# The first feed-forward's gate and up products in fourteen half-size pieces, and the modulation columns in quarters

**Trace summary.** One profiled execution on the slowest core, in us unless ns is written; L12 is line 12 of the kernel. 1 busy time (PEld: TensorE's weight loads), 2 busy tenths in 40 slices (PEclk: granted clock), 3 DMA queues, 4 the chain that ended last, 5 costly groups with the idle time before them and its releaser, 6 DMA issues.

```text
span 2764.0 us, 42258 instructions; the slowest of 8 cores (2756.5 to 2764.0 us)
## 1 busy us (share of the span) xinstructions
PE 2570.3 (93%) x14099; PEld 1326.0 (48%) x14099; DVE 1459.0 (53%) x2347; ACT 703.0 (25%) x938; POOL 808.1 (29%) x649
## 2 busy tenths in 40 slices
PE   0489999999999999999669999998999999999999
PEld 0246666666666666445324444443444444444444
DVE  0121566666666666553553555326566665665666
ACT  1343322333322320375440000115111111111110
POOL 1147667676767660002440000000000000000000
PEclk9889999999999999999879999998999999999999
DMA  9999898888898985052214454452544544445443
GB/s 210 180 154 142 133 136 134 135 135 136 131 141 129 142 128 84 16 102 48 35 31 69 69 84 76 78 92 46 92 78 83 91 74 88 88 74 91 84 77 137
DMA packets 76527, 280.23 MB, mean 101 GB/s; under 512 B 8608, under 2 KB 9248, under 8 KB 76064
## 3 DMA queue, kind: packets, MB, share of 16 engines
q0 software_dynamic: 71136, 257.46, 58.2%
q1 hardware_dynamic: 5184, 20.07, 2.1%
HBM read 526.53 MB, written 8.39 MB: 194 GB/s over the span
## 4 chain that ended last, share of the span: by engine, by line
PE 87%; DVE 4%; DMA 3%; issue 2%; ACT 2%; another core or an unknown queue 1%; SPq 0%; POOL 0%; DVEq 0%; ACTq 0%; POOLq 0%
PE ps L431 24%; PE ps L502 18%; PE ps L409 15%; PE ps L512 10%; PE ps L714 8%; PE ps L588 4%; PE ps L718 4%; DMA xT_s<-xT 1%; PE ps L384 1%; DMA ring<-w_gb 1%; DVE xT_s L1063 1%; PE ps L492 1%; PE ps L397 0%; DVE sumA L1259 0%
## 5 line engine op out<-in xcount | busy, mean ns | idle before, releaser
L1063 DVE SCALAR_TENSOR_TENSOR xT_s<-ps,der,xT_s 128x384 f32<-128x384 f32 (+2 forms) x1456 | 884.8, 659 | 260.2 <-PE ps L409 148.1
L431 PE MATMUL ps<-hT,ring 128*128 128x384 bf16 x4128 | 689.5, 326 | 0.0
L431 PEld LDWEIGHTS ps<-hT,ring 128*128 128x128 bf16 x4128 | 403.7, 98 | 266.8 <-issue 1.2
L1375 POOL TENSOR_TENSOR acc<-prod,acc 128x2048 f32<-128x2048 f32 x98 | 443.5, 4526 | 154.0 <-ACT prod L829 153.5
L409 PE MATMUL ps<-act,ring 128*128 128x384 bf16 (+2 forms) x2112 | 366.2, 326 | 0.0
L512 PE MATMUL ps<-act,ring 128*128 128x512 bf16 x1408 | 336.5, 379 | 0.0
L1172 DVE TENSOR_TENSOR act<-sg,ps 128x384 bf16<-128x384 f32 x132 | 73.0, 553 | 430.9 <-PE ps L431 389.4
L409 PEld LDWEIGHTS ps<-act,ring 128*128 128x128 bf16 x2112 | 201.8, 98 | 142.8 <-issue 0.3
L502 PE MATMUL ps<-hT,ring 128*128 128x512 bf16 x1008 | 238.1, 379 | 0.9 <-DVE act L1095 0.9
L714 PE MATMUL ps<-hT,ring 128*128 128x512 bf16 x1024 | 233.1, 381 | 4.5 <-ACT mixedT L947 3.0
L1365 POOL DMA_DIRECT2D ring<-w_f_down x88 | 47.0, 534 | 615.3 <-PE ps L502 479.4
(11 more groups left out here) (138 smaller groups left out, 2021.3 us busy)
## 6 DMA issues: line engine op xcount, KB each, us to landing
ring<-w_f_gu POOLq DMA_DIRECT2D x176, 512.0 KB, 8.0
ring<-w_ada POOLq DMA_DIRECT2D x144, 512.0 KB, 11.1
ring<-w_f_down POOLq DMA_DIRECT2D x88, 512.0 KB, 6.7
xT_s<-xT SPq DMA_DIRECT2D x16, 576.0 KB, 41.5
ring<-w_ga POOLq DMA_DIRECT2D x16, 512.0 KB, 6.2
ring<-w_up POOLq DMA_DIRECT2D x16, 512.0 KB, 6.3
ring<-w_gb POOLq DMA_DIRECT2D x16, 512.0 KB, 6.3
ring<-w_o POOLq DMA_DIRECT2D x16, 512.0 KB, 6.0
```

The costliest lines, as they stand in the source:

```text
L431: o = e.matmul(banks[b][:, 0:n], tiles[part, j][:, kc, :], hT[:, kc, b0:b1], start=kc == 0, stop=kc == 15)
L1063: e.scalar_tensor_tensor(out=xT[:, m, b0:b1], in0=banks[b][:, 0:b1 - b0], scalar=gate_v[gate][:, m:m + 1], in1=xT[:, m, b0:b1], op0=ALU.mu ...
L1375: e.tensor_tensor(out=accb if kc == 15 else acc, in0=prod, in1=acc, op=ALU.add).then_inc(*up("acc", (i, kc)))
```

**Starting point.**

| | before |
|---|---|
| median of 3 runs (lowest to highest) | 2766.87 us (2765.19 to 2832.47) |
| the profiled execution's own time | 2765.51 us |
| its span (slowest core) | 2764.0 us |
| spans of the 8 cores | 2756.5 to 2764.0 us |
| mean granted TensorE clock of a core | 0.977 to 0.978 |
| TensorE (PE) busy | 2570.3 us, 93% |
| VectorE (DVE) busy | 1459.0 us, 53% |
| GpSimd (POOL) busy | 808.1 us, 29% |
| ScalarE (ACT) busy | 703.0 us, 25% |
| chain that ended last | PE 87%, DVE 4%, DMA 3%, issue 2%, ACT 2% |

**Task.**

```python
for l in range(DEPTH):
    mod = (jax.nn.silu(c) @ w_ada[l] + b_ada[l]).reshape(B, 3 * N_SUB, 1, D)

    h = modulate(rms_norm(x, g_ffn1[l]), mod[:, 0], mod[:, 1])
    x = x + 0.5 * mod[:, 2] * swiglu(h, w_ffn1_gu[l], w_ffn1_down[l])

    h = modulate(rms_norm(x, g_mix[l]), mod[:, 3], mod[:, 4])
    z = h @ w_in[l]
    u_pool, q, k, v, ga, gb = jnp.split(z, split_idx, axis=-1)
    y_pool = multiscale_pool(u_pool, pool_mix[l], pool_scale[l]) @ w_pool_up[l]
    y_attn = swa_sink_attention(...) @ w_attn_up[l]
    merged = jax.nn.sigmoid(ga) * y_pool + jax.nn.sigmoid(gb) * y_attn
    x = x + mod[:, 5] * (merged @ w_o[l])

    h = modulate(rms_norm(x, g_ffn2[l]), mod[:, 6], mod[:, 7])
    x = x + 0.5 * mod[:, 8] * swiglu(h, w_ffn2_gu[l], w_ffn2_down[l])
```

**Patch.** In f1, from j = 1 on, gate and up are computed by Strassen's algorithm: K is halved (chunks 0 to 7, 8 to 15), the tokens are halved (576 each), and gate and up are the two columns of the weight matrix. The seven products of 8 matmuls are each cut in two pieces `r` of 288 tokens, so fourteen pieces of 8 matmuls take the place of six sums of 16 on 384 tokens. The vector engine makes four weight sums of 128x1024 bf16 for each j (`f1_sum`), and four token sums once in the start (`token_sums`); ScalarE copies six pieces out of PSUM for each j, and the vector engine adds six others to them. The down products now sum four j in PSUM instead of two and rotate over three banks. In f1 the ring has 8 slots instead of 12, since the token sums lie where four were; 3 more join for its tail, and an eighth in the gates.

The modulation columns are summed in quarters of 512 columns: one ring tile now holds four chunks of one quarter, and ScalarE and GpSimd work on 128x512. Columns 6 and 7 leave f1 and are worked out beside the mixer's gates, eight pieces for each of its 16 column tiles.

```diff
-NSLOT = 12
+NSLOT = 15
 NBASE = 7
-F2X = (9, 10, 11)
+PLACES = {"f1": (11,), "tail": (12, 13, 14), "mix": (), "gates": (7,), "f2": (9, 10, 11)}
+ADA_F1 = (2, 3, 4, 5, 8)
+ADA_MIX = (6, 7)
 GD = 4
 NGD = NJ // GD
+LASTG = NGD - 3
...
+ALLOWED = {"f1": ("f1",), "tail": ("f1", "mix"), "mix": (), "gates": ("mix",), "f2": ("f2",)}
...
+            usable = [s for s in extra if s in PLACES[phase] and phase_of(tag) in ALLOWED[phase]]
+            if usable:
                 s = usable[0]
                 extra.remove(s)
+                if when.get(s, "f1") != phase:
+                    entered[tag] = phase
+                when[s] = phase
...
+    f1h = [sb(f"f1h{k}", (128, 576), F32) for k in (1, 2, 5)]
+    f1s = [sb(f"f1s{k}", (128, 8, 128), BF16) for k in (1, 2, 4)]
+    act = [sb(f"act{i}", (128, TT), BF16) for i in range(8)]
+    sg = [act[6 + i].bitcast(F32)[:, 0:384] for i in range(2)]
+    place_t = place[0]
+    f1t = [sb(f"f1t{k}", (128, 8, 576), BF16) for k in (1, 2, 4)]
+    rstd1 = sb("rstd1", (128, TT), F32, place_t)
+    for i in range(3):
+        ring.append(sb(f"ring{NBASE + 5 + i}", (128, SLOT), BF16, 201664 + 2 * SLOT * i))
+    acc1 = sb("acc1", (128, 4, 128), F32)
+    prod1 = [sb(f"prod1{i}", (128, 4, 128), F32) for i in range(2)]
+    accb1 = sb("accb1", (128, 4, 128), BF16)
+    assert place[0] <= top + 2 * SLOT * 4
+    half0, half1 = slice(0, 576), slice(576, 1152)
+    F11, F12 = hT[:, 0:8, half0], hT[:, 0:8, half1]
+    F21, F22 = hT[:, 8:16, half0], hT[:, 8:16, half1]
+    FT1, FT2, FT4 = f1t
+    FT3 = F12
...
+    FOURTEEN = (("p1", 0, 0), ("p1", 1, 0), ("p5", 0, 0), ("p2", 0, 1), ("p5", 1, 2), ("p2", 1, 1), ("p6", 0, 2),
+                ("p6", 1, 1), ("p3", 0, 2), ("p3", 1, 1), ("p7", 0, 1), ("p7", 1, 1), ("p4", 0, 0), ("p4", 1, 0))
+
+    def tiles_of_step(j):
+
+        if j == 2 * GD:
+            return list(range(GD))
+        return [j - GD - 1] if GD <= j - GD - 1 < GD * (LASTG + 1) else []
+
+    def fourteen(j):
+
+        ts = tiles_of_step(j)
+        ds = [("d", t, 4 * (t % 4) + m, tb) for t in ts for tb in (2, 1, 0) for m in range(4)]
+        for i, (name, r, n) in enumerate(FOURTEEN):
+            yield name, i, r, None
+            yield from ds[:n * len(ts)]
+            ds = ds[n * len(ts):]
...
+    def micros(mods):
+
+        return [(i, q, 4 * t + kk) for i in mods for q in range(4) for t in range(4) for kk in range(4)]
+
+    ADA1 = {}
+    ADA_LATER = {}
+    todo = micros(ADA_F1)
+    for j in range(1, NJ):
+        places = (1, 2, 3, 5, 7, 8, 9, 10, 11, 12) if j < 5 else (1, 3, 5, 7, 9, 10, 11, 12)
+        for i in places:
+            if todo:
+                ADA1[j, i] = todo.pop(0)
+                if ADA1[j, i][2] == 15:
+                    ADA_LATER[j + 1] = ADA1[j, i][0:2]
...
+    ADA2 = {}
+    todo = micros(ADA_MIX)
+    for m in range(NCH):
+        for tb in range(2):
+            for w in range(4):
+                ADA2[m, tb, w] = todo.pop(0)
...
+        def ada_sum(i, q, b, src):
+            key = ("ada", i, q)
+            b, before = K.bank(key, b)
             e.wait_ge(*K.empty(before))
-            e.wait_ge(*at("acc", (i, 15)))
-            for ch in range(NCH):
-                o = e.matmul(banks[7][:, ch:ch + 1], accb[:, ch * 128:(ch + 1) * 128], ones[:, 0:1], start=True, stop=True)
-            o.then_inc(*up("ada", (i, 15)))
+            e.wait_ge(*at("acc", (i, q, 15)))
+            for ch in range(4):
+                o = e.matmul(banks[b][:, ch:ch + 1], src[:, ch, :], ones[:, 0:1], start=True, stop=True)
+            o.then_inc(*up("ada", key))
...
+            def product(j, name, r, w, src, b, first):
+                for kc in range(8):
+                    o = e.matmul(banks[b][:, 0:288], w[:, kc, :], src[:, kc, 288 * r:288 * r + 288], start=first and kc == 0,
+                                 stop=kc == 7, skip_group_check=not first)
+                o.then_inc(*up("pr1", (j, name, r)))
...
+            def turn():
+                n_d[0] += 1
+                return 5 + n_d[0] % 3
+
+            def down(tile, t, m, tb):
+                key = ("f1", t // 4, m, tb)
+                b, before = K.bank(key, turn())
+                b0, b1 = TB1[tb]
+                e.wait_ge(*K.empty(before))
+                for jj in range(GD):
+                    o = e.matmul(banks[b][:, 0:384], tile[:, 512 * jj + 128 * (m % 4):512 * jj + 128 * (m % 4) + 128],
+                                 act[(GD * (t // 4) + jj) % 8][:, b0:b1], start=jj == 0, stop=jj == GD - 1)
+                o.then_inc(*up("dn", key))
...
+                for what, i, r, tb in fourteen(j):
+                    if what == "d":
...
+                    if what == "p1":
+                        if r == 0:
+                            loaded(("f1", "g", j))
+                        b, before = K.bank(("x", j, r), r)
+                        e.wait_ge(*K.empty(before))
+                        product(j, what, r, a[:, 0:8, :], F11, b, True)
+                    elif what == "p5":
+                        b, before = K.bank(("z", j, r), 3 + r)
+                        e.wait_ge(*K.empty(before))
+                        e.wait_ge(*at("ws1", (j, 1)))
+                        if j == 1:
+                            e.wait_ge(*at("ts1", (1, 6)))
+                        product(j, what, r, s1, FT1, b, True)
+                    elif what == "p2":
+                        b, before = K.bank(("y", j, r), 2)
+                        e.wait_ge(*K.empty(before))
+                        product(j, what, r, a[:, 8:16, :], F21, b, True)
+                        if r == 1:
+                            give(("f1", "g", j), "pr1", (j, "p2", 1))
+                    elif what == "p6":
+                        e.wait_ge(*at("cp1", (j, 1, r)))
+                        e.wait_ge(*at("ws1", (j, 2)))
+                        if j == 1:
+                            e.wait_ge(*at("ts1", (2, 6)))
+                        product(j, what, r, s2, FT2, r, False)
+                    elif what == "p3":
+                        e.wait_ge(*at("cp1", (j, 5, r)))
+                        e.wait_ge(*at("ws1", (j, 4)))
+                        product(j, what, r, s4, F22, 3 + r, False)
+                    elif what == "p7":
+                        e.wait_ge(*at("cp1", (j, 2, r)))
+                        e.wait_ge(*at("ws1", (j, 3)))
+                        if j == 1:
+                            e.wait_ge(*at("ts1", (3, 6)))
+                        product(j, what, r, u[:, 0:8, :], FT3, r, False)
                     else:
...
+                        e.wait_ge(*at("cb1", (j, 22, r)))
+                        if j == 1:
+                            e.wait_ge(*at("ts1", (4, 6)))
+                        product(j, what, r, u[:, 8:16, :], FT4, r, False)
+                        if r == 1:
+                            give(("f1", "u", j), "pr1", (j, "p4", 1))
+                    if i == 3 and j in ADA_LATER:
+                        ada_sum(*ADA_LATER[j], turn(), accb1)
+                    ada_at(ADA1.get((j, i)))
...
+                if m >= 2 and mm == 0:
+                    ada_sum(ADA_MIX[(mp - 1) // 4], (mp - 1) % 4, 7, accb2)
...
+                        ada_at(ADA2[m, tb, w])
...
+            i, q, kc = micro
+            tag = ("ada", i, q, kc // 4)
+            s = ring_slot.get(tag, 0)
+            if kc % 4 == 0:
+                e.wait_ge(*at(f"slot{s}", tag))
+            if kc >= 3:
+                e.wait_ge(*at("acc", (i, q, kc - 2)))
+            elif kc == 0 and before is not None:
+                e.wait_ge(*at("acc", (*before, 15)))
+            e.activation(out=prod[kc % 2] if kc else acc, in_=ring[s][:, 512 * (kc % 4):512 * (kc % 4) + 512].rearrange("p (a b) -> p a b", a=4),
+                         func=AF.Copy, scale=scf[:, kc:kc + 1]).then_inc(*up("prod", micro))
...
+            def kept(j, name, i, r, bank, dst):
+                e.wait_ge(*at("pr1", (j, name, r)))
+                e.activation(out=dst[:, 288 * r:288 * r + 288], in_=banks[K.held.get(bank, 0)][:, 0:288],
+                             func=AF.Copy).then_inc(*up("cp1", (j, i, r)))
+
+            h1, h2, h5 = f1h
+            for j in range(1, NJ):
+                for what, i, r, tb in fourteen(j):
+                    if what == "p1":
+                        if j > 1:
+                            e.wait_ge(*at("act", ("f1", j - 1, 0, r)))
+                        kept(j, what, 1, r, ("x", j, r), h1)
+                    elif what == "p5":
+                        if j > 1:
+                            e.wait_ge(*at("act", ("f1", j - 1, 1)))
+                        kept(j, what, 5, r, ("z", j, r), h5)
+                    elif what == "p2":
+                        e.wait_ge(*at("cb1", (j, 11, r)))
+                        e.activation(out=h1[:, 288 * r:288 * r + 288], in_=h1[:, 288 * r:288 * r + 288],
+                                     func=AF.Silu).then_inc(*up("sg", ("f1", j, 0, r)))
```

(187 more changed lines are left out.)

220 lines of the change are left out of this document (130 added, 90 removed).

**Effect.** Run time went up by 1.3%.

The changed kernel takes 2802.53 us (median of 4 runs, 2798.14 to 2843.35) beside 2766.18 us before (2765.19 to 2832.47). The ratio is 1.0128, with a 95% interval of 1.011 to 1.0146: slower by 1.3%, inside the band of 2%, but clearly beyond what the measurement leaves open. 2711 us was forecast. In some executions two or four of the cores ran at a lower granted clock than the others and the time is longer; the medians here take in all executions, the ratios leave out the slowest of that kind.

The account below looks back on a forecast made before the run. The prediction took TensorE to bound the first feed-forward. From 2767 us it took off 70 for saved matmuls and added 14 given back, which makes 2711 us, range 2688 to 2748.

Parts of the forecast that it names:

- what the gates would give back: Mixer's gates: TensorE waits for ScalarE and then GpSimd at gate pair starts, about 1 us eight times.
- the gain of the first feed-forward: First feed-forward: Strassen's products were to take 59 to 83 us off, taken as 70.
- TensorE bounds the first feed-forward: First feed-forward: TensorE is busy for all 200 us of a stretch, VectorE for 61% and GpSimd for 66%.
- The matmuls saved: First feed-forward: 4128 matmuls (663 us) removed, 4816 shorter ones (580 to 604 us) added.
- VectorE and GpSimd fit into a step of 22 us: First feed-forward: VectorE's about 15 us and GpSimd's work fit each step, hardly in the first seven of 14 us.
- Given back: Gate waits, a shorter ring and a tight GpSimd in the first steps cost 14 us in all.
- a shorter ring: Weight-load ring: fewer slots, counted within the 14 us given back, with no size of its own.
- The strongest way to slower: First feed-forward: GpSimd and VectorE hold each other up, costing 111 us, giving 2822 us; slower had chance 0.03.

**Why the prediction was wrong.**

2711 us was forecast, with a range of 2688 to 2748; the kernel took 2802.5. The direction was wrong, mainly through one term, what the gates would give back; the gain of the first feed-forward, 45.5 us against 70, fell short as well. The main cause of the measured outcome is the work of modulation columns 6 and 7 behind the mixer's gates: with it left out the kernel took 2709.98 us against 2769.5 before, with it 2802.5. It lengthened the gates stage from 465 to 547 us, and some 45 to 57 of these 82 us come from one detail of it. GpSimd issues the weight loads into the slots of a ring in SBUF, and its program has the eight quarter pieces of a column tile ahead of the three loads into the slots that this tile frees, so the loads go out late, the first of them 10 to 12 us after the product that frees the `ga` tile's slot, and all at once; with these loads issued where their slots come free, and nothing else changed, TensorE's waits for loads in the gates fell from 55 to 5.5 us and the kernel took 2762.1 us. With the sums over partitions with ones moved later as well, the gates were 3 to 14 us shorter still; the 21 to 29 us that then remain over the kernel without the two columns were not taken apart.

Step by step:

- TensorE bounds the first feed-forward, before and after: right. It is busy for 196.5 of 200 us there after the change.
- The matmuls saved, 59 to 83 us, taken as 70: the matmuls were sized well, the waits too small (82 us of matmuls went and 70 were counted on, which leaves 12 for hand-overs). A step of the kernel before shows the price of a 384-column matmul:

```profile
997.76 5.36 PE L431 MATMUL ps<-hT,ring 128*128 128x384 bf16 x32
...
1005.57 5.36 PE L431 MATMUL ps<-hT,ring 128*128 128x384 bf16 x32
```

  These 7.81 us hold 32 of them and 16 of the down products, so 162.7 ns each (the 160.5 ns of the prediction came from a count with single-column matmuls in it). The new pieces, in the changed kernel:

```profile
613.82 1.14 PE L486 MATMUL ps<-hT,ring 128*128 128x288 bf16 x8
614.80 0.81 PE L502 MATMUL ps<-act,ring 128*128 128x384 bf16 x4
615.45 2.12 PE L486 MATMUL ps<-f1t,ring 128*128 128x288 bf16 x16
617.95 0.53 PE L486 MATMUL ps<-hT,ring 128*128 128x288 bf16 x3 [0.38 <-DVE act L1342]
```

  Eight start 0.98 us ahead of what follows them: 122.5 ns each. 4128 of the one kind went and 4816 of the other came, which saves 4128 x 162.7 - 4816 x 122.5 = 82 us. For the price of one matmul the Trainium skill, "TensorE: Matmul & The Clock Gate", section "Wait — 56ns, not 53.3ns?", has the columns at 2.4 GHz and about 2.5 ns on top, 162.5 and 122.5 ns as an estimate by that rule; both of these rows agree. The stage gained only 45.5 us, since TensorE now waits in it, 25 us by the list of waits (the changed kernel, its first feed-forward from 170 to 1080 us), where the same list before had nothing behind the start:

```profile
PE ps L486 <- DVE act L1342: 13.9, 34, 1.0
PE ps L486 <- DVE f1h L1304: 7.3, 7, 1.6
PE ps L486 <- ACT f1h L990: 3.7, 3, 2.5
```

  The first row is a hand-over in most steps: the first piece of the next j writes the bank that the vector engine is still reading. A wait costs about 0.16 us more than it shows, as in the row at 617.95: from 615.45, sixteen matmuls of 122.5 ns end at 617.41, and 0.54 us pass, of which 0.38 are listed. If all 44 of these waits do, that makes some 7 us, an estimate from this row. The rest, about 4 us, is not traced to an instruction.
- VectorE and GpSimd fit into a step of 22 us, tight in the first seven: right for the long steps, but in the first seven they did not quite fit. Some 14 us of the waits above, more than half, lie before 300 us. A weight sum, 0.68 us in the prediction, took 0.96 to 1.52 us on average from 170 to 290 us, by its place in the step.
- Given back, 14 us in all, for the gates and for the tight first steps together: this is the step that failed. The gates alone gave back 82 us. For TensorE's eight sums over partitions with ones the prediction had 8 us (13.9 us of waits measured, three of them 2.9 us long), but it held nothing for the loads of the gates' own weights, for which TensorE waited 55 us. The prediction counted what the added pieces do to TensorE by themselves, and put down "a shorter ring" for the rest. In truth GpSimd issues all weight loads, in program order, and the diff shows the pieces ahead of the loads. The trace of before had the warning: in the gates, TensorE already waited for a load four times, 6.6 us in all, with only 7 slots and 5 of them in use.
- The strongest way to slower was a mutual hold-up of GpSimd and VectorE in the first feed-forward, 2822 us. It did not come about: the stretch from 500 to 700 us has 3.5 us in which TensorE isn't busy, and the early steps have the 14 us of waits named above, which that forecast had too.

**What to carry to other kernels.**

Work that is moved to an engine which also issues the loads must be judged by what stands behind it in that engine's program, not by the engine's busy share: GpSimd was busy for 206 of the 547 us of the gates, and its lateness still cost some 50 us. Issue a load at the point where its slot comes free, ahead of any work that waits for another engine. A ring's spare slots and the promptness of its loads seem to cover for each other: holding the loads back cost 11 to 23 us with the `w_ada` tiles out of the ring and 45 to 57 us with them in it. So take from one only when the other is intact.

**What the hardware showed.**

A wait cost more than its length, through the clock. After 3.29 us of waiting for `w_o` and 2.84 us for `w_up`, the eight matmuls at 1586.77 took 3.57 us, and the eight at 1602.99, with nothing waited for before them, 1.89 us: half the pace, so 1.2 instead of 2.4 GHz. The windows of the changed kernel show the granted clock of that stretch at 0.89, and three stretches later at 1.00, where fewer waits fall:

```profile
1573.00:1633.00 60.00, 50.90 (x215) 21.41 (x214) 28.09 (x38) 11.02 (x18) 21.79 (x25) 0.89 0.53 97
...
1753.00:1813.00 60.00, 53.86 (x251) 23.92 (x250) 21.49 (x31) 16.34 (x27) 28.34 (x29) 1.00 0.63 112
```

The Trainium skill, "TensorE: Matmul & The Clock Gate", section "Part 1: The HAM clock gate (the "warmup" mystery)", names two states of its clock gate, the clock halved or full; these two durations agree. Busy time hides it, since slow matmuls count as busy.

GpSimd's addition of 128x512 took 1.32 us on average in f1, where a quarter of the 128x2048 one is 1.13 us: cut in four it costs 17% more. The vector engine's weight sums, 0.68 to 0.69 us from 400 to 900 us, took up to 1.52 us on average from 170 to 290 us, where GpSimd's additions come one behind the other:

```profile
L1280 DVE TENSOR_TENSOR ring<-ring,ring 128x1024 bf16<-128x1024 bf16 x8 | 12.2, 1522 | 0.0
L1279 DVE TENSOR_TENSOR f1s<-f1s,ring 128x1024 bf16<-128x1024 bf16 x8 | 9.7, 1218 | 8.8 <-PE ps L486 8.7
```

One at 210.89 us lasted 1.76 us, under three of GpSimd's additions that run from 209.06 to 213.77. That the two engines hold each other up was not tested by a run. The Trainium skill, "GPSIMD Engine Reference", section "1. Specifications", states that GpSimd shares its SBUF interfaces with VectorE and contends with its instructions that have two SBUF inputs; these sums have two, and the longer ones agree with it.

Left open: in the changed kernel the gates take 536 or 537 us on four cores and 546 to 549 us on the other four, in one execution and with the same program. The four are one of each pair of neighbours (0 and 1, 2 and 3, and so on): in each of the three executions between 2798 and 2804 us one core of every pair has a span 11 to 18 us longer than the other, and it is not always the same one. With the columns left out and the loads held behind the last product it is so again, 468 us on four cores with 9 to 10 us of waits for loads, 477 or 478 us on the others with 17 to 19. In that kernel the difference lies in the waits for loads; what makes one core of a pair wait longer was not tested.
